# Where one piece of the output rows, one head's queries and its search stand at the start of an expert gather

**Trace summary.** One profiled execution on the slowest core, in us unless ns is written; L12 is line 12 of the kernel. 1 busy time (PEld: TensorE's weight loads), 2 busy tenths in 40 slices (PEclk: granted clock), 3 DMA queues, 4 the chain that ended last, 5 costly groups with the idle time before them and its releaser, 6 DMA issues.

```text
span 1267.6 us, 14101 instructions
## 1 busy us (share of the span) xinstructions
PE 1141.4 (90%) x4824; PEld 697.4 (55%) x4824; DVE 867.0 (68%) x2320; ACT 312.1 (25%) x1006; POOL 332.2 (26%) x285
## 2 busy tenths in 40 slices
PE   9999999989999999999999998989787877777776
PEld 6866658767856677786556554544232323322322
DVE  2758735566445777863887777777778777777655
ACT  0125300244111232321133222232222222222222
POOL 0000000000011000000434644545644545454430
PEclk9999999999999999999999999999988999999999
DMA  8751256833145566446799999999999999999995
GB/s 346 305 200 67 100 199 254 305 115 133 67 199 197 207 213 227 195 182 250 306 403 402 423 422 422 422 423 423 424 423 423 424 423 424 423 424 423 423 422 215
DMA packets 54166, 389.10 MB, mean 307 GB/s; under 512 B 8104, under 2 KB 9640, under 8 KB 14800
## 3 DMA queue, kind: packets, MB, share of 16 engines
q0 software_dynamic: 37792, 269.63, 51.6%
q1 hardware_dynamic: 16304, 118.59, 24.6%
HBM read 387.12 MB, written 1.07 MB: 306 GB/s over the span
## 4 chain that ended last, share of the span: by engine, by line
PE 48%; DMA 35%; DVE 12%; ACT 2%; issue 2%; POOL 0%; SPq 0%; DVEq 0%; ACTq 0%
PE bank L567 14%; PE bank L561 13%; DMA wring<-peer_uv_in,arena 12%; DMA arena<-peer_uv_in,arena 12%; PE bank L1153 9%; DMA hT<-peer_uv_in,arena 5%; DMA const<-peer_uv_in,arena 5%; PE bank L969 2%; PE bank L596 2%; DVE arena L1652 2%; PE bank L642 1%; DVE arena L1660 1%; DMA wring<-w_in 1%; PE bank L628 1%; PE bank L792 1%
## 5 line engine op out<-in xcount | busy, mean ns | idle before, releaser
L1153 PE MATMUL bank<-arena 128*128 128x512 f32 x416 | 204.1, 623 | 44.0 <-ACT arena L1616 42.8
L1153 PE MATMUL bank<-wring,arena 128*128 128x512 f32 x384 | 179.7, 602 | 38.2 <-ACT arena L1616 38.1
L567 PE MATMUL bank<-hT,wring 128*128 128x256 f32 (+1 forms) x896 | 172.5, 351 | 1.9 <-ACT arena L1400 1.0
L2476 POOL TENSOR_TENSOR small<-small,const 128x1 f32<-128x1 f32 (+3 forms) x18 | 16.1, 897 | 572.2 <-DVEq L1664 261.0
L567 PEld LDWEIGHTS bank<-hT,wring 128*128 128x128 f32 x896 | 150.3, 190 | 25.7 <-issue 8.7
L1153 PEld LDWEIGHTS bank<-arena 128*128 128x128 f32 x416 | 78.2, 197 | 154.3 <-issue 84.5
L2380 DVE CUSTOM_DVE_ANT_0 arena<-arena 128x1024 f32<-128x1024 f32 x104 | 127.0, 1223 | 52.3 <-DMA arena<-peer_uv_in,arena 51.2
L2515 POOL DMA_INDIRECT arena<-peer_uv_in,arena x103 | 126.0, 1223 | 131.3 <-PE bank L1153 114.5
L2380 DVE CUSTOM_DVE_ANT_0 wring<-wring,arena 128x1024 f32<-128x1024 f32 x96 | 117.2, 1222 | 49.4 <-DMA wring<-peer_uv_in,arena 49.0
L1153 PEld LDWEIGHTS bank<-wring,arena 128*128 128x128 f32 x384 | 69.3, 190 | 134.7 <-issue 70.3
L2515 POOL DMA_INDIRECT wring<-peer_uv_in,arena x93 | 114.9, 1236 | 103.0 <-PE bank L1153 91.1
(11 more groups left out here) (260 smaller groups left out, 1498.2 us busy)
## 6 DMA issues: line engine op xcount, KB each, us to landing
wring<-w_in SPq DMA_DIRECT2D x22, 2048.0 KB, 8.4
wring<-ada_in SPq DMA_DIRECT2D x12, 2048.0 KB, 8.8
wring<-wo_in SPq DMA_DIRECT2D x5, 2048.0 KB, 8.0
wring<-br_in SPq DMA_DIRECT2D x2, 2048.0 KB, 9.3
arena<-pq_in SPq DMA_DIRECT2D x3, 1024.0 KB, 14.2
wring<-w1b_in SPq DMA_DIRECT2D x2, 1120.0 KB, 8.7
const<-const_in SPq DMA_DIRECT2D x1, 2188.5 KB, 17.8
arena<-cmp_in SPq DMA_DIRECT2D x2, 1024.0 KB, 10.8
```

The lines of the kernel that those rows point to most:

```text
L567: ins = pe.matmul(bank[:, at:at + n_tok], w[:, k, col:col + P], rhs[:, k, :], start=(k == 0), stop=(k == KC - 1))
L1153: ins = pe.matmul(sums_of[half][:, :], diag[:, at % NDIAG, :], v_row[slot_of[at]][:, half * 512:(half + 1) * 512], start=(n == 0), stop=(n ...
```

**Timings so far.**

| what | value |
| --- | --- |
| median of 3 runs | 1268.54 us (1267.27 to 1268.64) |
| profiled execution, its own time | 1269.45 us |
| its span | 1267.6 us |
| TensorE busy | 1141.4 us, 90% of the span |
| VectorE busy | 867.0 us, 68% |
| GpSimd busy | 332.2 us, 26% |
| ScalarE busy | 312.1 us, 25% |
| gathers (the software queue) | 269.63 MB, 51.6% of the 16 transfer engines' span |
| all transfers, 800 to 1200 us | 1.01 of the transfer engines, 423 GB/s |
| first gather issued | 603.83 us |

**Computes.**

```python
x = x + g1 * y_lat                                  # y_lat = merged @ w_out
x = x + g2 * _peer(_modulate(x, norm_ffn_g, sh2, sc2), w_query, sub_keys, expert_u, expert_v)

def block(xb):                                      # 128 tokens at a time
    q = (xb @ w_query).reshape(128, 8, 2, 128)      # 8 heads, two halves
    s = jnp.einsum('mhpd,hpnd->mhpn', q, sub_keys)  # 128 keys for each half
    s1, i1 = lax.top_k(s[:, :, 0], 16)
    s2, i2 = lax.top_k(s[:, :, 1], 16)
    cand = (s1[..., :, None] + s2[..., None, :]).reshape(128, 8, 256)
    cidx = (i1[..., :, None] * 128 + i2[..., None, :]).reshape(128, 8, 256)
    top, pos = lax.top_k(cand, 16)
    idx = jnp.take_along_axis(cidx, pos, axis=-1)   # 16 experts of 16384 per token and head
    g = jax.nn.softmax(top, axis=-1)
    act = jax.nn.gelu(jnp.einsum('mhkd,md->mhk', expert_u[idx], xb))
    return jnp.einsum('mhk,mhkd->md', g * act, expert_v[idx])
```

**Modification.** The piece `out_rows(1, 1)` (output rows of tile 1, half 1) runs on TensorE ahead of the rows, directly behind `out_rows(0, 1)`, and no longer behind row 1. `head_queries(1)` runs behind row 3 and no longer ahead of the rows; head 1's key scores behind row 5. Slots 6 and 16 are in the ring from the start, so rows 6 and 7 take them and row 8 the slot that row 0 had (`ONCE`, which leaves the ring after it); VectorE adds the output rows behind row 3 and not row 7. All 16 parts of head 1's search stand behind row 9, where eight stood behind row 3 and eight behind row 5. Of the query pieces, those of head 3 (chunk 1, parts 2 and 3) move from rows 11 and 13 to rows 13 and 17, `hs` 3 from 17 to 19, those of chunk 2 from 19, 23, 27, 31 to 21, 25, 29, 31, and those of chunk 0 for tile 1 from 17, 21, 25, 29 to 23, 35, 39, 43. Slots 1 and 2, which the last of these frees, enter the ring at row 52, not 37.

```diff
--- before.py
+++ after.py
@@ -380,8 +380,8 @@
         freed_by.update({n: ("pq", c, 3, 1) for c in range(4) for n in slots_in(("pq", 0, c))})
         freed_by.update({n: ("ps", 1, 3) for n in (13, 14, 15)})
         freed_by.update({n: ("bm", 1, 1) for n in (0, BRANCH_SLOT)})
-        new_slots = {0: [ONCE, 0, BRANCH_SLOT, GATES_SLOT] + slots_in(("wo2", 0, 0)), 8: slots_in(("wo2", 0, 1)),
-                     37: slots_in(("pq", 0, 0)), 78: slots_in(("pq", 0, 1)), 95: [5], 112: slots_in(("pq", 0, 2)), 122: [13, 14, 15]}
+        new_slots = {0: [ONCE, 0, BRANCH_SLOT, GATES_SLOT] + slots_in(("wo2", 0, 0)) + slots_in(("wo2", 0, 1)),
+                     52: slots_in(("pq", 0, 0)), 78: slots_in(("pq", 0, 1)), 95: [5], 112: slots_in(("pq", 0, 2)), 122: [13, 14, 15]}
         slot_of, use_no, last_user, fresh = [], [], {}, []
         for n in range(ROWS):
             fresh += new_slots.get(n, [])
@@ -392,16 +392,16 @@
             slot_of.append(r)
             use_no.append(sum(1 for q in slot_of[:-1] if q == r))
             last_user[r] = n
-            if r == ONCE and n > 1:
+            if r == ONCE and n:
                 last_user.pop(ONCE)
         sub = hT[:, :, 0:S].rearrange("p k (j n) -> p k j n", j=2)
 
 
         pieces = {}
-        plan = [(1, ("hs", 1)), (1, ("out",)), (5, ("q", 1, 0, 0)), (7, ("q", 1, 1, 0)), (9, ("hs", 2))]
-        plan += [(11, ("q", 1, 2, 0)), (13, ("q", 1, 3, 0)), (15, ("pT", 1)), (17, ("hs", 3))]
-        plan += [(row, ("q", 2, n, 0)) for n, row in enumerate((19, 23, 27, 31))] + [(33, ("ps", 0, 2))]
-        plan += [(row, ("q", 0, n, 1)) for n, row in enumerate((17, 21, 25, 29))]
+        plan = [(3, ("head1",)), (5, ("hs", 1)), (5, ("q", 1, 0, 0)), (7, ("q", 1, 1, 0)), (9, ("hs", 2))]
+        plan += [(13, ("q", 1, 2, 0)), (15, ("pT", 1)), (17, ("q", 1, 3, 0)), (19, ("hs", 3))]
+        plan += [(row, ("q", 2, n, 0)) for n, row in enumerate((21, 25, 29, 31))] + [(33, ("ps", 0, 2))]
+        plan += [(row, ("q", 0, n, 1)) for n, row in enumerate((23, 35, 39, 43))]
         plan += [(row, ("q", 3, n, 0)) for n, row in enumerate((37, 41, 45, 49))] + [(51, ("ps", 0, 3))]
         plan += [(row, ("q", 1, n, 1)) for n, row in enumerate((53, 57, 61, 65))]
         plan += [(row, ("q", 3, n, 1)) for n, row in enumerate((67, 71, 75, 79))]
@@ -419,7 +419,7 @@
 
         choice_at = {}
         for n in range(16):
-            choice_at.setdefault(3 if n < 8 else 5, []).append((1, n))
+            choice_at.setdefault(9, []).append((1, n))
         for h in range(2, TT * EH):
             first_row = 12 if h == 2 else 8 + 14 * (h - 2) if h < 6 else 16 * (h - 2)
             for n in range(16):
@@ -1141,7 +1141,7 @@
             branch("bm", mT, 1, 1)
             rows_back(0)
             out_rows(0, 1)
-            head_queries(1)
+            out_rows(1, 1)
             for t in range(TT):
                 sums_of = [job(("pv", t, half), "rot" if t else "acc") for half in range(2)]
                 for n in range(EH * TOPK):
@@ -1157,8 +1157,8 @@
                     ins.then_inc(sem("row_used"), 1)
                     if at + 1 == ROWS or group_of[at + 1] != group_of[at]:
                         for piece in filler(group_of[at]):
-                            if piece[0] == "out":
-                                out_rows(1, 1)
+                            if piece[0] == "head1":
+                                head_queries(1)
                             elif piece[0] == "hs":
                                 if piece[1] == 1:
                                     taken(pe, ("pq0", 1))
@@ -1614,13 +1614,14 @@
                         act.wait_ge(sem("row_used"), at + r + 1 - NDIAG)
                     w = (g % 4) * GROUP + r
                     act.activation(diag[:, (at + r) % NDIAG, :], ident, ACT.Copy, scale=wcur[:, w:w + 1]).then_inc(sem("diag_ready"), 1)
-                if at == 0:
+                if at == 4:
+                    x1_squares(1)
+                if at == 6:
                     head_queries(1)
+                if at == 8:
                     head_scores(1)
-                if at == 6:
-                    x1_squares(1)
                 for piece in filler(g - 1) if g else []:
-                    if piece[0] == "out" or piece == ("hs", 1):
+                    if piece[0] == "head1" or piece == ("hs", 1):
                         continue
                     if piece[0] == "hs":
                         head_scores(piece[1])
@@ -2402,7 +2403,7 @@
                     tt(g_dot[:, two], dots[:, these], gate_of[:, these], ALU.mult).then_inc(sem("gelu_dot"), 1)
                     dve.wait_ge(sem("gelu_sq"), g + 1)
                     stt(g_in[:, two], g_sq[:, two], GELU_C, dots[:, these], ALU.add, ALU.mult).then_inc(sem("gelu_in"), 1)
-                    if at > 5:
+                    if at > 9:
                         for which, part in due:
                             choose(which, part)
                         due = []
@@ -2413,7 +2414,7 @@
                     due = []
                     if at == 1:
                         rest_of_first()
-                    if at == 7:
+                    if at == 3:
                         out_rows(1, 1)
                 if head + 1 < TT * EH:
                     choice_weights(head + 1)
```

**Effect.** About level: a run takes 0.33% more time than it did.

The changed kernel takes 1271.36 us (1270.09 to 1273.12, 7 runs) against 1267.27 us (1266.36 to 1269.45, 7 runs) for the kernel before: a ratio of 1.0033, 95% interval 1.0023 to 1.0043, or 4.1 us slower by the medians. The two traces lie closer, since the profiled execution of before was one of its slowest (1269.45 us against 1271.36 us; spans 1267.6 and 1269.5 us). A size read from the two traces is therefore good to some 2 us. The first gather also starts at a slightly different time in each trace (602.3 to 604.0 us over all runs), so where two runs are compared closely, times are counted from the first gather. From the first to the last gather asked for it is 625.9 us before and 628.2 us after.

The account below looks back on a forecast made before the run. The prediction held the kernel bound by its indirect gathers from 603.8 us on, about 2.5 us a row. Its terms, -3.0 + 4.6 - 3.0 + 0.5 = -0.9 us, gave 1267.6 us; likeliest 1267.0 us, range 1262.8 to 1270.8.

Parts of the forecast that it names:

- a hole in the transfers at 625 to 630 us: Transfers at 165 GB/s while row 8 waits for a slot; earlier output rows would close it, -3.0 us.
- new holes behind the search: Gaps ahead of rows 16 and 17 while VectorE searches head 1: 1.4 and 3.2 us, together +4.6 us.
- slow stretches from 640 to 710 us: Stretches like the one at 379 GB/s should run nearer to 423 with query pieces moved later, -3.0 us.
- the rows where those pieces now stand: Pieces crowd rows 35 to 45, and the first chunk's two slots come at row 52, not 37: +0.5 us.
- The block's length: Head 1's search on VectorE in one block behind row 9, estimated at 9 us, from about 637 to 646 us.
- a second way: VectorE can't catch up before head 2's search at row 12; holes grow another 4 us, 1271.5 us; slower had 0.21.
- the reckoned start of its bytes: Row 17's transfer, held up behind the search, was forecast to start near 654.3 us, after a 3.2 us gap.
- the pace of the full queue: Gathers of 1 MB expert rows were taken at about 2.5 us a row, at 423 GB/s.

**Why the prediction was wrong.**

The prediction was 1267.0 us, in a range of 1262.8 to 1270.8; measured were 1271.36 us. It started from the 1268.54 us of three runs (seven runs give 1267.27) and added four terms: -3.0 us for a hole in the transfers at 625 to 630 us that closes, +4.6 us for new holes behind the search, -3.0 us for slow stretches from 640 to 710 us that query pieces moved to later rows leave free, and +0.5 us for the rows where those pieces now stand. That is -0.9 us, where the seven runs of each kernel show +4.1 us. A "row" is one gather of 1 MB; the search finds the indices of the next 16 rows.

**The cause of the loss.** It is the search of head 1 in one block behind row 9. It holds VectorE for 9.0 us (638.1 to 647.1 us) while no dot product runs. Row 16 has no index and row 10 no weight; without row 10, the slot for row 17 (one of the buffers that rows take in turn) isn't free. With this part alone in the kernel before, the time rose by 0.47% (interval 0.29 to 0.65%), 6.0 us, where the whole change cost 4.1 us. With the search left out, the changed kernel was 0.26% (0.13 to 0.39%) faster than the kernel before. Against the kernel before without its own search it was 0.15% faster (0.9974 against 0.9989), about as much as the noise of that comparison. So the rest of the change is no loss.

**What was right.** The kernel is bound by its gathers: both kernels move 423 GB/s from 800 to 1200 us, and the end shifts by what the transfers lose before. The Trainium skill, "DMA: Bandwidth & Descriptors", section "Where 436 GB/s comes from", puts the ceiling of the ports at 435 GB/s, with which 423 agrees. It also says there that from HBM about 358 GB/s binds, though it holds 425 GB/s measured for 16 MB beside it; the 423 GB/s of this one core contradict the 358, and the trace decides.

The hole at 625 to 630 us did close, as foretold with 3.0 us: at 640 us the changed kernel had moved 1.14 MB more, 2.7 us. The block's length, estimated at 9 us, was 9.0 us, and row 16 was asked for at 647.33 us where the forecast comes to some 646.8 us (its bytes at 648.6 us, less 1.8 us from request to bytes). The prediction also named a second way, by which VectorE can't catch up, since head 2's search starts at row 12, and the holes grow, to 1271.5 us. That is what happened, and being slower had been given a chance of only 0.21. That its number lay almost on the measured 1271.36 us is in part luck: it was counted from a start 1.3 us above the median of seven runs.

**The step that failed: the size of the new holes.** The sum had +4.6 us for them, two gaps ahead of rows 16 and 17, with the transfers full again as soon as row 17 was on its way. That VectorE would still be behind then was priced at nothing in the sum. From 645 to 670 us the transfers of the changed kernel moved 265, 190, 241, 370 and 416 GB/s in stretches of 5 us; against 423 that is 3.17 MB short, 7.5 us. Before lost 1.5 us there. What the runs showed in place of the step:

- VectorE sets when the next rows can be asked for, well past row 17. It was busy 18.8 of the 20 us from 640 to 660 us, and the chain that ended last lies nearly all on it from 638 to 665 us. Row 19 takes row 12's slot, and row 12's matmuls start 53.0 us after the first gather whether TensorE ran slowly before them or not.
- TensorE slows down after it has stood idle. It stopped at 645.1 us; the granted clock was 0.83 from 648 to 649 us and 0.50, the level of 1.2 GHz, from 649 to 655 us. Row 10's two matmuls took 3.6 us (650.70 to 654.27) and not the 1.8 us between the starts of rows 10 and 11 with the clock at 1.00 (649.50 to 651.32 in the run with 6 extra matmuls). So row 17 was asked for at 654.75 us, not at the 652.5 us that belong to the reckoned start of its bytes at 654.3 us. The Trainium skill, "TensorE: Matmul & The Clock Gate", Part 1, says that an idle array falls to half its rate and activity releases it; the trace agrees.
- A gather on its own isn't moved in 2.5 us. The sum took the pace of the full queue for row 16. It was alone: 98, 180, 352, 385 and 33 GB/s in the microseconds from 649 to 654, 1 MB in about 4 us. This by itself cost nothing, since row 17's request waits for row 10 and not for row 16's bytes; but row 17 began as slowly (115 and 270 GB/s from 656 to 658 us).

The clock is real, but it isn't what sets the time here. With 6 extra matmuls in the gap it stayed at 1.00, row 17 came 1.8 us sooner behind row 16 (5.63 against 7.42 us), and the kernel took 1.0029 of the time before (1.0020 to 1.0038) against 1.0033. Row 12's matmuls then stood 2.08 us waiting for their weight, row 19 was asked for as late as without the extra matmuls (55.3 and 55.2 us after the first gather), and the transfers from 645 to 670 us were again 7.5 us short. A bubble removed on TensorE was met again by a wait for VectorE. A later start of head 2's search, which would test this from the other side, was not tried.

**The credit for the moved pieces fits.** The terms were -3.0 us for the slow stretches and +0.5 us for the crowded rows. Alone in the kernel before, these pieces with the later slots gave 0.14% (0.05 to 0.23%), 1.8 us (0.6 to 2.9), against the 2.5 us of the two terms together. From 640 to 710 us the sum expected a net loss of 1.6 us (4.6 - 3.0); by the stretches it was 4.8 us (7.85 us short of 423 GB/s after, 3.05 before). Nearly all of that difference is the new holes' 7.5 us instead of 4.6.

**What became of the gain of the output rows is open.** The lead of 2.7 us at 640 us, which came from running one piece of the output rows ahead of the gathers, was a lag of 2.5 us at 660 us. Part of it only waited. With just the block added, rows 16 and 17 were asked for 44.5 and 52.0 us after the first gather; with the output rows ahead as well, at 43.7 and 51.2 us, 0.8 us sooner. The transfers from 645 to 670 us were 5.9 us short with the block alone and 7.5 us in the changed kernel. By the times, block alone (+0.47%) and pieces alone (-0.14%) already make the measured +0.33%, which leaves the output rows about zero; from the intervals that is good to some 0.2%, 2.9 us, if the parts add at all. By single traces, from the first to the last gather asked for, it took 625.9 us before, 632.0 with the block alone, 624.4 with the pieces alone and 628.2 with everything, which leaves the output rows a gain of 2.3 us. With the search left out of both kernels, the changed one was 2.0 us ahead at 640 us (13.09 against 12.24 MB) and 1.2 us shorter from the first to the last gather (622.0 against 623.3 us). The output rows alone were not tried.

For the same reason the account is closed only in the traces: 2.7 us gained until 640 us and 4.8 us lost from there to 710 us are a loss of 2.1 us, and the two traces show 2.2 us from the first to the last gather. The 4.1 us of the medians are 2 us more, since the traced execution of before took 1269.45 us, 2.2 us above its median.

**What to carry to other kernels.**

Work that hides behind a queue of transfers has to be shorter than what is queued, counted to the point where the next transfer can be *asked for*: here 9.0 us of search, then two dot products, a weight and a matmul. From the start of the search to the request for row 17 that was 16.7 us (638.1 to 654.8 us), with one request, row 16's, between; what was queued kept the transfers near 423 GB/s only until 647 us. A block of that length belongs in a hole that exists anyway: where the search stood before, in two halves around a hole that the slots made, it cost 1.4 us, and in one block 7.5 us. Before a new hole is priced, ask which engine is behind when it ends, and for how long; a cure on another engine is given back. Add the slow restart of the queue as well.

**What the runs showed of the hardware.**

A single indirect gather of 1 MB in an empty queue took about 4 us of transfer (98 to 385 GB/s), against 2.5 us a row at 423 GB/s with several under way. TensorE's granted clock fell to 0.50 within 4 us of its last matmul at 645.1 us and stood at 1.00 again from 656 us, 5 us after matmuls had begun at 650.70 us; with 5.3 us of extra matmuls in the gap it never fell. A float32 matmul of 128x512 in full flow stood as two entries of the timeline, 0.43 us each, which is why 12 of them were 10.46 us (x24).
